# A two-layer mixer and mixture-of-experts trunk: expert tiles of 160 rows instead of 128, with the weights stationary in the first product

## The chip, the cores and the metric

The kernel runs on one core of a Trainium2 chip. The metric is the device time of one execution in microseconds (us). Before the change three executions took 2991.39, 2996.42 and 2984.74 us, with a median of 2991.39 us.

## What is computed

Two layers work on x of 1024 rows by 1024 columns. Each layer has a mixer (a large input projection, four kinds of token mixing, gates, an output projection, a layer norm), which the change leaves alone, and then a mixture of experts:

```python
def grouped_moe(x, w_router, b_router, w_e_in, w_e_out):
    probs = softmax(xt @ w_router + b_router)            # 16 experts in 4 groups
    # best group of each row, then the best two experts inside it
    order = jnp.argsort(flat_e)                          # the 2048 (row, expert) pairs by expert
    xs = xt[order // TOP_K]
    h = lax.ragged_dot(xs, w_e_in, group_sizes)          # 1024 -> 2 x 512
    h_gate, h_up = jnp.split(h, 2, axis=-1)
    y = lax.ragged_dot(silu(h_gate) * h_up, w_e_out, group_sizes)   # 512 -> 1024
    y = y * weight
    out = zeros.at[tok].add(y)
x = layer_norm(ALPHA * x + out)
```

Weights and activations are fp32. With the inputs of setup_inputs() the reference's router gives the 16 experts these numbers of rows: layer 0: 126, 123, 120, 139, 103, 113, 134, 118, 134, 143, 130, 163, 132, 115, 131, 124; layer 1: 133, 130, 113, 130, 106, 122, 125, 125, 133, 127, 106, 158, 148, 119, 136, 137.

## The kernel before

Every large product is made in fp16 from two parts: an operand is split into a scaled high part (ScalarE, a copy with a scale) and a low part (VectorE, `low_part`, line 1051), and three matmuls (high-high, high-low, low-high) add up in PSUM.

The expert stage of a layer works through tiles. A tile is up to 128 rows of one expert, so an expert with more than 128 rows takes two. The router part (lines 1408 to 1546) finds for each (row, expert) pair its tile and its place in it, by a running count over the experts; the inverse map (which row stands in place p of tile i) is a matmul of two one-hot tables, PLACE and PICK (line 2075), and VectorE writes it to `src_row` (line 1505). A second such matmul (line 2125) brings the routing weights to `row_wt`. VectorE also writes a table `tab` with the expert of each tile and the number of experts loaded up to each tile, which all engines read into registers. The number of tiles is data (`last`).

For each tile i:
- GpSimd gathers the tile's rows from DRAM by an indirect DMA into ROW (line 601) and, at the end, adds the result rows into y_sum in DRAM by an indirect DMA with add (line 618), each after a small copy of the indices (lines 607, 615).
- TensorE turns ROW with 8 fp32 transposes into PC (`transpose_rows`, line 1642), ScalarE and VectorE split it into ROWS (lines 932, 1564).
- `first_product` (line 2096): for each of 8 blocks of 128 inner elements, 3 part pairs and 2 halves, a matmul with the turned rows as the stationary 128x128 operand and 512 columns of the expert's matrix moving: 48 matmuls into PA. Gate is in one bank, up in the other, rows on the partitions.
- ScalarE takes silu of the gate (line 940), VectorE multiplies (line 1572), TensorE turns the result with 4 transposes (`transpose_hidden`, line 2104), and ScalarE and VectorE split it into HIDS (lines 936, 1568).
- `second_product` (line 2115): 4 x 3 x 2 = 24 matmuls of 512 columns into PB; ScalarE scales them by the routing weight into YROW (`store_rows`, line 947), after the scatter of the tile before has landed (line 946).

The expert's matrices (4 MB and 2 MB in fp32) come in 8 + 4 DMAs of 512 KB issued by SyncE (lines 531 and 537), into one buffer each, WEI and WEO; ScalarE and VectorE split each piece into EIS and EOS (lines 921 and 927, and 1051), one buffer each. A piece of WEI is loaded again once it was split (`ei_lo`); a piece of EIS is overwritten once the tile before has used it (`wei_used`). Loads and splits are skipped where the next tile has the same expert (`If(c1 < c2)`).

The order of TensorE's work is written out by hand:

```python
with pe.Fori(0, last) as i:
    c1, c2 = loads(pe, i), loads(pe, i + 1)
    first_product(i + 1, c2)
    transpose_rows(i + 2)
    second_product(i, c1)
    transpose_hidden(i + 1)
second_product(last, loads(pe, last))
```

One turn of this loop is called a step below. ScalarE's step (`act_step`, line 949) is: split the next expert's WEI, store_rows(i - 1), split hidden i, split WEO, silu(i + 1), split rows i + 2. VectorE follows in the same order (lines 1591 to 1599), GpSimd gathers tile i + 2 and then adds the rows of tile i - 1. After the last tile SyncE waits for all scatters (line 562) and reads y_sum back for the second layer norm (line 568).

Of the kernel before, what the change touches and what calls it, by code (L numbers as in the profile page):

```python
# [70 lines left out]
TILES = 2 * T // P + E  # L71
# [25 lines left out]
for _name, _width in (("ident", 128), ("ident_b", 64), ("causal_b", 64), ("rmask", 512), ("qdec", 256), ("kdec", 4), ("gtile", 2),  # L97
                      ("cos", 256), ("sin", 512), ("c_mid", 128), ("c_cum", 128), ("c_rest", 128), ("c_end", 2),
                      ("before_b", 64), ("ones_b", 64), ("ones", 16), ("thr", 8), ("iota128", 128), ("tokid", NT),
                      ("mhalf", 4)):  # L100
# [5 lines left out]
def trunk(nc, x, mem, w_in, b_in, w_mem_kv, hgrn_lb, hgrn_norm_g, w_branch, w_out, ln_g, ln_b,  # L106
          w_router, b_router, w_e_in, w_e_out, consts, chunk_mask, out):
    with ExitStack() as ctx:
# [18 lines left out]
        x1_rows = dram("x1_rows", [T + P, D])  # L127
        y_sum = dram("y_sum", [T + P, D])
# [61 lines left out]
        ROW = RA[:, 4 * T:5 * T]  # L190
        ROWS = RA[:, 6 * T:7 * T].bitcast(F16).rearrange("p (s n) -> p s n", s=2)
        EIS = XT[:, :].bitcast(F16).rearrange("p (s k n) -> p s k n", s=2, k=KD)
        EOS = W[1][:, 0:8, :].rearrange("p k n -> p (k n)").bitcast(F16).rearrange("p (s k n) -> p s k n", s=2, k=KF)
        YROW = WK[:, 2048:3072]
        src_row = BR[:, NT * P:NT * P + TILES].bitcast(U32)
        row_wt = BR[:, NT * P + TILES:NT * P + 2 * TILES]
        at_row = BR[:, NT * P + 2 * TILES:NT * P + 2 * TILES + 2].bitcast(U32)
        PICK = BR[:, 0:NT * P].bitcast(F16).rearrange("p (a s) -> p a s", a=2 * NT)
        PLACE = WK[:, T:2 * T].bitcast(F16).rearrange("p (a r) -> p a r", a=2 * NT)
        X1S = WK[:, 2 * T:3 * T].bitcast(F16).rearrange("p (s k q) -> p s k q", s=2, k=KD)  # L200
        HIDS = WK[:, 1024:1536].bitcast(F16).rearrange("p (s n) -> p s n", s=2)
# [36 lines left out]
        inv_a = sem("inv_a", 2)  # L238
        inv_mm = sem("inv_mm", 2)
        inv_ok = sem("inv_ok", 2)  # L240
# [109 lines left out]
        hid_tr = sem("hid_tr")  # L350
# [14 lines left out]
        passed = sem("passed")  # L365

# [65 lines left out]
        def _(sp):  # L432
# [47 lines left out]
            with sp.Fori(0, LAYERS) as l:  # L480
# [38 lines left out]

                sp.wait_ge(tab_ok, at(tab_ok, 1))  # L520
# [5 lines left out]
                def load_ei(i, before):  # L526
                    e = sp.value_load(tab[0:1, bass.ds(i, 1)], min_val=0, max_val=E - 1)
                    for k in range(KD):

                        sp.wait_ge(ei_lo, before * KD + (k + 1))  # L530
                        sp.dma_start(WEI[:, k, :], w_e_in[l, e, k * P:(k + 1) * P, :]).then_inc(wei_ld[k], 16)

                def load_eo(i, before):
                    e = sp.value_load(tab[0:1, bass.ds(i, 1)], min_val=0, max_val=E - 1)
                    for k in range(KF):
                        sp.wait_ge(eo_lo, before * KF + (k + 1))
                        sp.dma_start(WEO[:, k, :], w_e_out[l, e, k * P:(k + 1) * P, :]).then_inc(weo_ld[k], 16)


                with sp.If(loads(sp, 0) < loads(sp, 1)):  # L540
                    load_ei(1, e0 + 1)
                with sp.Fori(1, last) as i:

                    c0, c1, c2 = loads(sp, i - 1), loads(sp, i), loads(sp, i + 1)
                    with sp.If(c1 < c2):
                        load_ei(i + 1, c1)
                    with sp.If(c0 < c1):
                        load_eo(i, c0)
                c0, c1 = loads(sp, before_last), loads(sp, last)
                with sp.If(c0 < c1):  # L550
                    load_eo(last, c0)

                with sp.If(l < LAYERS - 1):
                    later = lambda s, n: NEXT * per[s.name] + n
                    load_unit(later, NEXT, 0)
                    sp.wait_ge(mt_st, 16)
                    sp.wait_ge(eo_lo, loads(sp, last) * KF + KF)
# [4 lines left out]
                sp.wait_ge(y_st, (g0 + last + 1) * 16)  # L562
# [11 lines left out]
        def _(pool):  # L574
# [13 lines left out]
            with pool.Fori(0, LAYERS) as l:  # L588
# [14 lines left out]

                def gather_tile(i):

                    pool.wait_ge(row_tr, g0 + i + l)
                    nc.gpsimd.tensor_copy(at_row[:, 0:1], src_row[:, bass.ds(i, 1)]).then_inc(at_src, 1)
                    pool.wait_ge(at_src, g0 + i + (l + 1))
                    pool.sem_inc(passed, 1)
                    gather(at_row[:, 0:1])  # L610

                def add_rows(i):

                    pool.wait_ge(y_ev, g0 + i + 2)
                    nc.gpsimd.tensor_copy(at_row[:, 1:2], src_row[:, bass.ds(i, 1)]).then_inc(at_dst, 1)  # L615
# [6 lines left out]
                pool.wait_ge(zero_st, 32)  # L622
                pool.wait_ge(inv_ok, at(inv_ok, 1))
                pool.sem_inc(passed, 1)
                gather(src_row[:, 0:1])
                pool.wait_ge(tab_ok, at(tab_ok, 1))
                pool.wait_ge(y_init, at(y_init, NT * 16))
# [6 lines left out]
                gather(src_row[:, 1:2])  # L634
                pool.wait_ge(row_tr, g0 + (l + 2))
                pool.sem_inc(passed, 1)
                gather(src_row[:, 2:3])
# [14 lines left out]
        def _(act):  # L652
# [52 lines left out]
            act.dma_start(x1_rows[T:T + P, :], zeros).then_inc(zero_st, 16)  # L705
            act.dma_start(y_sum[T:T + P, :], zeros).then_inc(zero_st, 16)
# [3 lines left out]
            with act.Fori(0, LAYERS) as l:  # L710
# [218 lines left out]
                def row_high(i):  # L929

                    act.wait_ge(row_tr, g0 + i + (l + 1))
                    nc.scalar.activation(ROWS[:, 0, :], flat(PC), ACT.Copy, scale=SX).then_inc(row_hi, 1)

                def hidden_high(i):
                    act.wait_ge(hid_tr, g0 + i + 1)
                    nc.scalar.activation(HIDS[:, 0, :], PD[:, 0, :], ACT.Copy, scale=SX).then_inc(hid_hi, 1)

                def silu(i):
                    act.wait_ge(wei_used, (g0 + i + 2) * KD)
                    nc.scalar.activation(WK[:, 0:FE], PA[:, 0, :], ACT.Silu, scale=UN).then_inc(hid_sil, 1)  # L940

                def store_rows(i, after=True):
                    act.wait_ge(weo_used, (g0 + i + 2) * KF)

                    if after:
                        act.wait_ge(y_st, (g0 + i) * 16)
# [1282 lines left out]
```

## Time and profile before

| | |
|---|---|
| runs | 2991.39, 2996.42, 2984.74 us |
| span of the profiled execution | 2985.5 us (its own time lies with the span; no other time of it is recorded) |
| TensorE matmuls busy | 2771.1 us, 93% |
| VectorE, ScalarE, GpSimd busy | 1536.7, 1176.3, 263.1 us |
| first products, second products (busy) | 510.8, 260.9 us |
| matmuls of the two | 2304 and 1152, which is 48 tiles of 48 and 24 |
| HBM traffic | 342.86 MB read, 56.63 MB written |

Busy time is the union of the recorded intervals of a group. A matmul's recorded duration includes its way through the array, so back-to-back matmuls overlap in the record; what a stream of them costs is the distance of their starts. PEld are the loads of the stationary operand. "DMA share" is the sum of the packets' times over 16 DMA engines and the length of the stretch, so that it can pass 1.

### The profile page before, as it was taken

Reading aid. Unit: us, or ns where it says so; the run is one execution under the profiler, and the core shown is the slowest. Engines: PE = TensorE matmul, PEld = TensorE weight load, DVE = VectorE, ACT = ScalarE, POOL = GpSimd, SP = SyncE. Lnnn points to the kernel's source line nnn. Section 1 sums busy time; section 2 is a strip of 40 time slices with the busy share of each in tenths; the row PEclk is TensorE's granted clock in tenths of the full one; section 3 lists DMA queues with packets and bytes.
Section 4 is the critical chain, followed back from the end, with each engine's and each line's share of the span. In section 5 each row is a group of like instructions: output and inputs, shape, how many; then the busy total and the mean of one; then the engine's idle time right before and its main releaser. Section 6 shows DMA issues by size and latency. Waiting matters only on the chain.

```text
span 2985.5 us, 47308 instructions
## 1 busy us (share of the span) xinstructions
PE 2771.1 (93%) x15812; PEld 1448.1 (49%) x15813; DVE 1536.7 (51%) x2439; ACT 1176.3 (39%) x1886; POOL 263.1 (9%) x224
## 2 busy tenths in 40 slices
PE   8998999999999599999789999999999995999993
PEld 5555554554444344545445555555544443444451
DVE  4334463343346676756544336634433456577763
ACT  3244413222232156656542443222222321476664
POOL 0000000000000023322200000000000000133320
PEclk9999999999999799999889999999999997999997
DMA  7200011111114379977731000011111154699974
GB/s 263 71 29 1 29 36 36 36 39 51 54 64 184 134 281 340 336 259 227 265 126 57 30 27 11 28 36 52 38 54 52 50 203 164 213 339 367 345 255 146
DMA packets 150842, 397.57 MB, mean 133 GB/s; under 512 B 13636, under 2 KB 58992, under 8 KB 149968
## 3 DMA queue, kind: packets, MB, share of 16 engines
q1 hardware_dynamic: 133040, 326.54, 30.1%
q0 software_dynamic: 14816, 54.12, 7.1%
q10 hardware_dynamic: 2816, 14.68, 1.3%
q8 instruction: 102, 1.67, 0.2%
q14 instruction: 68, 0.56, 0.1%
HBM read 342.86 MB, written 56.63 MB: 134 GB/s over the span
## 4 chain that ended last, share of the span: by engine, by line
PE 79%; DVE 6%; issue 5%; ACT 3%; DMA 3%; PEld 2%; DVEq 1%; ACTq 1%; PEldq 0%; SPq 0%; POOL 0%; POOLq 0%
PE PA L2096 15%; PE PA L1647 10%; PE PA L1648 10%; PE PA L1649 10%; PE PB L2115 8%; PE PC L1642 3%; PE PB L1649 3%; PE PB L1648 3%; PE PB L1647 3%; PE PD L1647 2%; PE PD L1649 1%; PE PD L1648 1%; DMA W<-in_w_in_dram 1%; DVE WK L1146 1%; PE PA L1775 1%
## 5 line engine op out<-in xcount | busy, mean ns | idle before, releaser
L2096 PE MATMUL PA<-XT,RA 128*128 128x512 f16 x2304 | 510.8, 382 | 7.5 <-DVE RA L1051 4.1
L1647 PE MATMUL PA<-XT,W 128*128 128x512 f16 x1216 | 462.0, 380 | 0.8 <-issue 0.8
L1648 PE MATMUL PA<-XT,W 128*128 128x512 f16 x1216 | 461.7, 380 | 0.0
L1649 PE MATMUL PA<-XT,W 128*128 128x512 f16 x1216 | 461.1, 379 | 0.0
L2096 PEld LDWEIGHTS PA<-XT,RA 128*128 128x128 f16 x2304 | 226.5, 99 | 273.9 <-issue 12.8
L1051 DVE SCALAR_TENSOR_TENSOR XT<-OT,XT 128x1024 f16<-128x1024 f32 x256 | 294.8, 1221 | 40.2 <-ACT XT L921 40.2
L845 ACT ACTIVATE WK<-PA,bT 128x512 f32<-128x512 f32 x128 | 88.0, 687 | 495.4 <-PE PA L1649 494.9
L1051 DVE SCALAR_TENSOR_TENSOR W<-W 128x512 f16<-128x512 f32 (+2 forms) x320 | 199.9, 661 | 133.7 <-ACT W L664 122.1
L2115 PE MATMUL PB<-W,WK 128*128 128x512 f16 x1152 | 260.9, 384 | 6.7 <-DVE W L1051 4.4
L921 ACT ACTIVATE XT<-OT 128x1024 f16<-128x1024 f32 x240 | 230.7, 1043 | 44.7 <-issue 41.8
L1302 DVE SCALAR_TENSOR_TENSOR MKV<-WK,PB 128x512 f32<-128x512 f32 x96 | 66.0, 688 | 339.0 <-PE PB L1649 339.0
L664 ACT ACTIVATE W<-W 128x512 f16<-128x512 f32 (+2 forms) x320 | 181.1, 601 | 137.4 <-DVE W L1051 87.3
L1649 PEld LDWEIGHTS PA<-XT,W 128*128 128x128 f16 x1216 | 119.1, 98 | 144.0 <-issue 0.8
L1647 PEld LDWEIGHTS PA<-XT,W 128*128 128x128 f16 x1216 | 120.6, 99 | 139.4 <-issue 3.0
L1648 PEld LDWEIGHTS PA<-XT,W 128*128 128x128 f16 x1216 | 119.0, 98 | 134.9
L2115 PEld LDWEIGHTS PB<-W,WK 128*128 128x128 f16 x1152 | 113.5, 99 | 136.0 <-issue 8.3
L1051 DVE SCALAR_TENSOR_TENSOR W<-RA,W 128x1024 f16<-128x1024 f32 x128 | 148.3, 1222 | 5.5 <-ACT W L927 5.5
L1647 PE MATMUL PA<-W,XT 128*128 128x512 f16 (+1 forms) x384 | 132.5, 345 | 2.6 <-issue 1.4
L618 POOL DMA_INDIRECT y_sum<-WK,BR x48 | 130.1, 2711 | 40.4 <-POOL BR L615 37.7
L1648 PE MATMUL PA<-W,XT 128*128 128x512 f16 (+1 forms) x384 | 132.2, 344 | 0.0
L1649 PE MATMUL PA<-W,XT 128*128 128x512 f16 (+1 forms) x384 | 132.2, 344 | 0.0
L598 POOL TENSOR_TENSOR st<-st,CO 128x4 f32<-128x4 f32 x16 | 16.2, 1012 | 1299.1 <-DVE st L1352 1299.1
(359 smaller groups left out, 4144.8 us busy)
## 6 DMA issues: line engine op xcount, KB each, us to landing
OT<-in_w_e_in_dram SPq DMA_DIRECT2D x256, 512.0 KB, 7.6
RA<-in_w_e_out_dram SPq DMA_DIRECT2D x128, 512.0 KB, 8.2
W<-in_w_in_dram SPq DMA_DIRECT2D x104, 512.0 KB, 4.5
W<-in_w_branch_dram SPq DMA_DIRECT2D x32, 256.0 KB, 4.7
W<-in_w_out_dram SPq DMA_DIRECT2D x16, 512.0 KB, 5.2
x_rows<-RC SPq DMA_DIRECT2D x16, 512.0 KB, 5.0
y_sum<-RC SPq DMA_DIRECT2D x16, 512.0 KB, 5.8
OT<-y_sum SPq DMA_DIRECT2D x16, 512.0 KB, 4.2
```

Source lines behind the costliest of these rows:

```text
L618: nc.gpsimd.indirect_dma_start(y_sum, bass.IndirectOffsetOnAxis(at_row[:, 1:2], 0), YROW, None, compute_op=ALU.add).then_inc(y_st, 16)
L664: nc.scalar.activation(WS[slot][:, k, 0, 0:n], W[slot][:, k + SPARE, 0:n], ACT.Copy, scale=SW).then_inc(w_hi, 1)
L845: nc.scalar.activation(TH[g % 2], PA[:, g % 2, :], ACT.Tanh, bias=bT[:, 6 + n * KD + d:7 + n * KD + d], scale=0.5 * UN).then_inc(g_sig, 1)
L921: nc.scalar.activation(EIS[:, 0, k, :], WEI[:, k, :], ACT.Copy, scale=SW).then_inc(ei_hi, 1)
L1051: return stt(dst, src, scale, high, ALU.mult, ALU.subtract)
L1302: stt(acc if place == 0 else ups, TH[g % 2], 1.0, up, ALU.add, ALU.mult).then_inc(g_mul, 1)
L1642: q = nc.tensor.transpose(flat(dst)[:, k * P:(k + 1) * P], src[:, k * P:(k + 1) * P], ident)
L1647: mm(dst, lhs(0), rhs(0), start=first, stop=False)
L1648: mm(dst, lhs(0), rhs(1), start=False, stop=False)
L1649: return mm(dst, lhs(1), rhs(0), start=False, stop=last)
L2096: q = mm(PA[:, half, :], ROWS[:, a, k * P:(k + 1) * P], EIS[:, b, k, half * HALF:(half + 1) * HALF], start=k == 0 and a + b == 0, stop=k = ...
L2115: q = mm(PB[:, half, :], HIDS[:, a, k * P:(k + 1) * P], EOS[:, b, k, half * HALF:(half + 1) * HALF], start=k == 0 and a + b == 0, stop=k = ...
```

## The change

Tiles have R = 160 rows: 128 (RM) and a rest of 32 (RR). The table of loads stays, the table of experts goes: SyncE loads the experts 1 to 15 in fixed order, each piece as soon as its buffer is free, in a loop that stands ahead of the wait for the router's table. The first product has a 128x128 block of the expert's matrix stationary and 160 turned rows moving, so its result comes out with the hidden index on the partitions and `transpose_hidden` goes. The second product has the first 128 hidden rows stationary as before, into PD, and the rest of 32 rows is a product of its own in four column groups of TensorE: group j writes partitions 32j to 32j+31 of YR and takes the quarter j of the 1024 columns. Gather and scatter get a second indirect DMA each, of 128 quarter rows of 1 KB. The router makes a second place table, PLACE_R, and its matmuls for the rest, also in four column groups. The shape of the buffers follows.

```diff
-TILES = 2 * T // P + E
+RM = P
+RR = 32
+R = RM + RR
+RQ = P // RR
+DQ = D // RQ
+TILES = 30
...
+                with sp.Fori(1, E) as e:
+                    for k in range(KD):
+                        sp.wait_ge(ei_lo, (e + e0) * KD + (k + 1))
+                        sp.dma_start(WEI[:, k, :], w_e_in[l, e, k * P:(k + 1) * P, :]).then_inc(wei_ld[k], 16)
+                    for k in range(KF):
+                        sp.wait_ge(eo_lo, (e + e0) * KF + (k + 1))
+                        sp.dma_start(WEO[:, k, :], w_e_out[l, e, k * P:(k + 1) * P, :]).then_inc(weo_ld[k], 16)
...
                     gather(at_row[:, 0:1])
+                    gather_rest(at_row[:, 1:2])
...
-                    nc.gpsimd.indirect_dma_start(y_sum, bass.IndirectOffsetOnAxis(at_row[:, 1:2], 0), YROW, None,
+                    nc.gpsimd.indirect_dma_start(y_sum, bass.IndirectOffsetOnAxis(at_row[:, 2:3], 0), YROW, None,
                                                  compute_op=ALU.add).then_inc(y_st, 16)
+                    nc.gpsimd.indirect_dma_start(y_quarters, bass.IndirectOffsetOnAxis(at_row[:, 3:4], 0), YROW_R, None,
+                                                 compute_op=ALU.add).then_inc(y_st, 16)
...
                 def row_high(i):
...
-                    nc.scalar.activation(ROWS[:, 0, :], flat(PC), ACT.Copy, scale=SX).then_inc(row_hi, 1)
+                    nc.scalar.activation(rest_rows(0), XR.rearrange("p (k r) -> p k r", k=KD), ACT.Copy, scale=SX)
+                    nc.scalar.activation(ROWS[:, 0, :, 0:RM], flat(PC).rearrange("p (k q) -> p k q", k=KD), ACT.Copy,
+                                         scale=SX).then_inc(row_hi, 1)
...
-                    nc.scalar.activation(YROW, flat(PB), ACT.Copy, scale=row_wt[:, bass.ds(i, 1)]).then_inc(y_ev, 1)
+                    nc.scalar.activation(YROW, flat(PD), ACT.Copy, scale=row_wt[:, 0, bass.ds(i, 1)])
+                    nc.scalar.activation(YROW_R, YR, ACT.Copy, scale=row_wt[:, 1, bass.ds(i, 1)]).then_inc(y_ev, 1)
...
+        def hid_gate(k):
+
+            return PA[:, k // 2, k % 2 * R:(k % 2 + 1) * R]
+
+        def hid_up(k):
+            return PA[:, k, 2 * R:3 * R] if k < 2 else PB[:, 0, (k - 2) * R:(k - 1) * R]
...
+                ts(rank_f, rank_f, -float(RM), None, ALU.add)
+                v.drain()
+                tt(PLACE_R, over(rank_f, RR), co("iota128")[:, 0:RR].unsqueeze(1).to_broadcast([P, 2 * NT, RR]), ALU.is_equal
+                   ).then_inc(inv_a, 1)
...
+                pe.wait_ge(inv_a, at(inv_a, 2))
+                for i in range(2 * NT):
+                    for j in range(RQ):
+                        q = mm(PC[j * RR:(j + 1) * RR, 1, 0:TILES], PLACE_R[:, i, :], PICK[:, i, 0:TILES], start=i == 0,
+                               stop=i == 2 * NT - 1)
+                q.then_inc(inv_mm, 1)
...
-                        for a, b in ((0, 0), (0, 1), (1, 0)):
-                            for half in range(2):
-                                q = mm(PA[:, half, :], ROWS[:, a, k * P:(k + 1) * P],
-                                       EIS[:, b, k, half * HALF:(half + 1) * HALF],
-                                       start=k == 0 and a + b == 0, stop=k == KD - 1 and a == 1)
+                        for b, dst in enumerate((hid_gate(0), hid_gate(2), hid_up(2), hid_gate(1), hid_gate(3), hid_up(3),
+                                                 hid_up(0), hid_up(1))):
+                            n = (0, 2, KF + 2, 1, 3, KF + 3, KF, KF + 1)[b]
+                            for s, x in ((0, 0), (0, 1), (1, 0)):
+                                q = mm(dst, EIS[:, s, k, n * P:(n + 1) * P], ROWS[:, x, k, :],
+                                       start=k == 0 and b < 3 and s + x == 0, stop=k == KD - 1 and s == 1,
+                                       skip_group_check=True)
...
+                def rest_product(i, ahead):
+                    if ahead:
+                        pe.wait_ge(row_lo, g0 + i + (l + 3))
+                    for k in range(KF):
+                        for a, b in ((0, 0), (0, 1), (1, 0)):
+                            for j in range(RQ):
+                                q = mm(YR[j * RR:(j + 1) * RR, :], HIDS[:, a, k, RM:R], EOS[:, b, k, j * DQ:(j + 1) * DQ],
                                        start=k == 0 and a + b == 0, stop=k == KF - 1 and a == 1)
                         q.then_inc(weo_used, 1)
...
                 with pe.Fori(0, last) as i:
                     c1, c2 = loads(pe, i), loads(pe, i + 1)
                     first_product(i + 1, c2)
+
+                    pe.wait_ge(y_ev, g0 + i + 1)
                     transpose_rows(i + 2)
                     second_product(i, c1)
-                    transpose_hidden(i + 1)
+                    rest_product(i, True)
                 second_product(last, loads(pe, last))
+                rest_product(last, False)
```

`transpose_rows` makes 8 transposes of ROW and 2 of the rest, ROW_R, whose 128 partitions hold the four quarters of 32 rows. `inv_ok` has a third step, and the first transposes wait for its second, the rest's `src_row`.

## Rows read from the trace of the kernel before

**Rows 1.** The page's first two parts: busy time, and 40 slices of the span

```profile
PE 2771.1 (93%) x15812; PEld 1448.1 (49%) x15813; DVE 1536.7 (51%) x2439; ACT 1176.3 (39%) x1886; POOL 263.1 (9%) x224
...
PEclk9999999999999799999889999999999997999997
DMA  7200011111114379977731000011111154699974
```

**Rows 2.** Windows over all engines: one step, and 50 us of layer 1

```profile
core 0: us, PE busy (x) PEld busy (x) DVE busy (x) ACT busy (x) POOL busy (x), PEclk, DMA share, GB/s
1120.40:1137.25 16.85, 16.85 (x87) 8.43 (x85) 8.81 (x9) 9.80 (x11) 3.00 (x4) 1.00 1.03 352
2650.00:2700.00 50.00, 50.00 (x251) 25.01 (x250) 43.21 (x41) 39.52 (x45) 21.11 (x12) 1.00 1.03 378
```

**Rows 3.** Timeline of TensorE, one step of layer 0 (start, duration, both us)

```profile
1103.55 10.52 PE L2096 MATMUL PA<-XT,RA 128*128 128x512 f16 x48
1113.91 1.04 PE L1642 MATMUL PC<-CO,RA 128*128 128x128 f32 x8
1114.78 5.34 PE L2115 MATMUL PB<-W,WK 128*128 128x512 f16 x24
1119.96 0.60 PE L2104 MATMUL PD<-CO,WK 128*128 128x128 f32 x4
```

**Rows 4.** Timelines: matmuls of 260 and of 16 columns, and in two column groups

```profile
102.40 0.27 PE L1647 MATMUL PA<-W,XT 128*128 128x260 f16 x1
102.51 0.27 PE L1648 MATMUL PA<-W,XT 128*128 128x260 f16 x1
...
1020.96 0.17 PE L1649 MATMUL PD<-WRS,WK 128*128 128x16 f16 x1
...
1021.04 0.17 PE L1649 MATMUL PD<-WRS,WK 128*128 128x16 f16 x1
...
166.92 1.09 PE L1821 MATMUL PD<-WK,MKV 128*64 128x128 f32 x16
```

**Rows 5.** DMA queues, 2650 to 2700 us: packets, MB, share of 16 engines

```profile
q1 hardware_dynamic: 4479, 16.29, 82.3%
q0 software_dynamic: 702, 2.61, 20.8%
```

**Rows 6.** Groups by line and shape: ScalarE and VectorE in the expert stage

```profile
L921 ACT ACTIVATE XT<-OT 128x1024 f16<-128x1024 f32 x240 | 230.7, 1043 | 44.7 <-issue 41.8 <-DMA OT<-in_w_e_in_dram 2.9
L927 ACT ACTIVATE W<-RA 128x1024 f16<-128x1024 f32 x120 | 117.3, 1052 | 1.5 <-DMA RA<-in_w_e_out_dram 1.2 <-issue 0.2
L1051 DVE SCALAR_TENSOR_TENSOR XT<-OT,XT 128x1024 f16<-128x1024 f32 x256 | 294.8, 1221 | 40.2 <-ACT XT L921 40.2
L947 ACT ACTIVATE WK<-PB,BR 128x1024 f32<-128x1024 f32 x48 | 53.0, 1103 | 117.4 <-DMA y_sum<-WK,BR 76.0 <-PE PB L2115 41.3
```

**Rows 7.** Timeline of layer 1: from one store_rows over its scatter to the next

```profile
2666.91 1.09 ACT L947 ACTIVATE WK<-PB,BR 128x1024 f32<-128x1024 f32 x1
...
2670.31 4.63 DVE L1051 SCALAR_TENSOR_TENSOR W<-RA,W 128x1024 f16<-128x1024 f32 x4
2670.65 5.76 POOL L618 DMA_INDIRECT y_sum<-WK,BR  x1 [0.82 <-POOL BR L615]
...
2684.27 1.12 ACT L947 ACTIVATE WK<-PB,BR 128x1024 f32<-128x1024 f32 x1 [0.44 <-DMA y_sum<-WK,BR]
```

**Rows 8.** Timeline from the router's inverse map to the first product, layer 0

```profile
1038.48 0.59 PE L2075 MATMUL PC<-BR,WK 128*128 128x32 f16 x16 [8.48 <-DVE BR L1496]
...
1040.25 1.08 POOL L601 DMA_INDIRECT RA<-x_rows,BR  x1 [330.58 <-DVE BR L1505]
...
1045.12 1.96 PE L1642 MATMUL PC<-CO,RA 128*128 128x128 f32 x8 [6.05 <-DMA RA<-x_rows,BR]
...
1047.69 1.46 PE L2125 MATMUL PD<-BR,WK 128*128 128x96 f16 x16 [0.60 <-DVEq L1545]
```

**Rows 9.** Timelines at the ends: second expert, last tiles of layer 0, end

```profile
1068.17 12.20 PE L2096 MATMUL PA<-XT,RA 128*128 128x512 f16 x48 [3.01 <-DVE XT L1051]
...
1461.93 8.10 PE L2115 MATMUL PB<-W,WK 128*128 128x512 f16 x24 [4.38 <-DVE W L1051]
...
2935.20 7.04 PE L2115 MATMUL PB<-W,WK 128*128 128x512 f16 x24 [2.25 <-DVE WK L1051]
...
2944.70 1.57 POOL L618 DMA_INDIRECT y_sum<-WK,BR  x1 [0.78 <-POOL BR L615]
2950.66 16.09 SPq L568 DMA_DIRECT2D OT<-y_sum  x8
```

More of the change, by code:

```diff
@@ L126, in trunk @@
         mem_t = dram("mem_t", [P, 2 * KD * N_MEM], F16)
[L127 to L128 removed]
+        x1_rows = dram("x1_rows", [T + R, D])
+        y_sum = dram("y_sum", [T + R, D])
         keep_rate = dram("keep_rate", [LAYERS, BW])
@@ L524, in _ @@
                 g0 = sp.value_load(tab[0:1, TILES + 1:TILES + 2], min_val=0, max_val=TILES)
[L526 to L551, printed above, removed]
                 with sp.If(l < LAYERS - 1):
@@ L556, in _ @@
                     sp.wait_ge(mt_st, 16)
-                    sp.wait_ge(eo_lo, loads(sp, last) * KF + KF)
+                    sp.wait_ge(eo_lo, (E + 1) * KF)
                     sp.dma_start(RA[:, 0:KD * N_MEM].bitcast(F16), mem_t).then_inc(mt_ld, 16)
@@ L560, in _ @@
                     load_unit(later, NEXT, 1)
-                sp.wait_ge(y_st, (g0 + last + 1) * 16)
+                sp.wait_ge(y_st, (g0 + last + 1) * 32)
                 sp.sem_inc(passed, 1)
@@ L704, in _ @@
             act.wait_ge(zero_ok, 1)
-            act.dma_start(x1_rows[T:T + P, :], zeros).then_inc(zero_st, 16)
-            act.dma_start(y_sum[T:T + P, :], zeros).then_inc(zero_st, 16)
+            for rows in (x1_rows, y_sum):
+                act.dma_start(rows[T:T + P, :], zeros).then_inc(zero_st, 16)
+                act.dma_start(rows[T + P:T + R, :], zeros[0:RR, :]).then_inc(zero_st, 16)
             bias_columns(first)
@@ L2081, in _, with transpose_rows @@
                 g0 = pe.value_load(tab[0:1, TILES + 1:TILES + 2], min_val=0, max_val=TILES)
-                def transpose_rows(i, first=False):
-                    pe.wait_ge(row_ld, (g0 + i) * 16 + (l + 1) * 16)
-                    if not first:
+                def transpose_rows(i, lead=False):
+                    pe.wait_ge(row_ld, (g0 + i) * 32 + (l + 1) * 32)
+                    if not lead:
                         pe.wait_ge(row_lo, g0 + i + l)
-                    transposes(PC, ROW, 8).then_inc(row_tr, 1)
@@ L2090, in first_product @@
-                def first_product(i, c):
+                    transposes(PC, ROW, 8)
+                    for b in range(2):
+                        q = nc.tensor.transpose(XR.rearrange("p (j b r) -> p j b r", j=RQ, b=2)[:, :, b, :], ROW_R[:, b * P:(b + 1) * P], ident)
+                    q.then_inc(row_tr, 1)
+                def first_product(i, c, lead=False):
                     pe.wait_ge(row_lo, g0 + i + (l + 1))
+                    if not lead:
+                        pe.wait_ge(hid_ok, g0 + i)
@@ L2114, in second_product @@
                             for half in range(2):
-                                q = mm(PB[:, half, :], HIDS[:, a, k * P:(k + 1) * P],
-                                       EOS[:, b, k, half * HALF:(half + 1) * HALF],
+                                mm(PD[:, half, :], HIDS[:, a, k, 0:RM], EOS[:, b, k, half * HALF:(half + 1) * HALF],
+                                   start=k == 0 and a + b == 0, stop=k == KF - 1 and a == 1)
+                def rest_product(i, ahead):
[5 more added lines that the diff above has]
+                                q = mm(YR[j * RR:(j + 1) * RR, :], HIDS[:, a, k, RM:R], EOS[:, b, k, j * DQ:(j + 1) * DQ],
                                        start=k == 0 and a + b == 0, stop=k == KF - 1 and a == 1)
                         q.then_inc(weo_used, 1)
-                pe.wait_ge(inv_ok, at(inv_ok, 1))
+                pe.wait_ge(inv_ok, at(inv_ok, 2))
                 transpose_rows(0, True)
-                pe.wait_ge(inv_a, at(inv_a, 2))
+                pe.wait_ge(inv_a, at(inv_a, 3))
                 for i in range(2 * NT):
-                    q = mm(PD[:, 1, 0:3 * TILES], PLACE[:, i, :], PICK[:, i, TILES:4 * TILES], start=i == 0,
+                    q = mm(PD[:, 0, 0:3 * TILES], PLACE[:, i, :], PICK[:, i, TILES:4 * TILES], start=i == 0,
                            stop=i == 2 * NT - 1)
+                for i in range(2 * NT):
+                    for j in range(RQ):
+                        q = mm(PD[j * RR:(j + 1) * RR, 1, 0:3 * TILES], PLACE_R[:, i, :], PICK[:, i, TILES:4 * TILES],
+                               start=i == 0, stop=i == 2 * NT - 1)
                 q.then_inc(inv_mm, 1)
-                first_product(0, loads(pe, 0))
+                first_product(0, loads(pe, 0), True)
                 transpose_rows(1)
-                transpose_hidden(0)
                 with pe.Fori(0, last) as i:
```

120 lines of the change are left out of this document (67 added, 53 removed).

## The prediction

> **What bounds the kernel now.** I read the page's first parts first: TensorE is busy 93% of the span at a granted clock near full in all slices [rows 1]. The expert stages are the two stretches in which the DMA line rises to 6 to 9 tenths as well. Then the windows: in one expert step TensorE is busy 16.85 of 16.85 us at a clock of 1.00, VectorE and ScalarE at most 43.2 and 39.5 of 50 us, while the DMA share is 1.03 in both windows [rows 2]. So TensorE sets the pace of the expert stage, with DMA close behind wherever new experts follow each other. The timeline gives the inside of a step [rows 3]: first product from 1103.55 to 1113.91 (10.36 us, 48 matmuls, 215.8 ns each), 8 transposes to 1114.78 (0.87 us, 109 ns each), second product to 1119.96 (5.18 us, 24 at 215.8 ns), 4 transposes to 1120.40 (0.44 us). The stage holds 48 such steps: 48 x 16.85 = 808.8 us, 27% of the span.
>
> **How many steps are left.** A count over 128 rounded up gives 24 tiles in each layer from the reference's row counts, which are the 48 of the trace. Over 160 it gives 17 in layer 0 (only the expert with 163 rows needs two) and 16 in layer 1: 33 steps.
>
> **The new step on TensorE.** The first product becomes 8 x 8 x 3 = 192 matmuls of 160 columns, each with a load of its own. Streams with such loads run at 110 ns apart for 260 columns, at 26.7 ns for 16 (three matmuls in 0.08 us) [rows 4], and at 215.8 for 512 [rows 3]. 110 and 215.8 lie on 2.4 columns per ns plus about 2 ns. For 160 columns that makes 69 ns. The bounds are 67 (the stream alone) and 98 ns (the recorded length of one load, if none of it hid). I take 69, since the 16-column row shows that a full 128x128 fp16 load fits in under 27 ns: 192 x 69.2 = 13.3 us, against 10.36. The second product stays 5.18 us. The transposes go from 12 to 10: 1.09 us. The rest product is 4 x 3 x 4 = 48 matmuls of 256 columns in four column groups. The trace has two groups of 64 columns: 16 fp32 matmuls of 128 columns start within 1.09 - 0.27 = 0.82 us, 55 ns apart [rows 4], half of the 109 ns that the full-width fp32 transposes of as many columns take. 256 fp16 columns take about 109 ns alone, so four groups side by side give 27 ns each and 1.3 us; two by two 2.6 us; one after the other 5.2 us. Less than the 26.7 ns of the smallest pitch isn't to be had. I take 1.3. Sum: 13.3 + 5.18 + 1.09 + 1.3 = 20.87 us.
>
> **The Trainium skill against it.** The row of 16 columns says that loads are hidden. The Trainium skill, page TensorE: Matmul & The Clock Gate, section Back-to-back issue gap, says that in a sustained stream of loads and matmuls both set the distance, 81 ns at 128 columns and 131 ns at 512. By a straight line between them an estimate for 160 columns is 85 ns, and the step would be 3.0 us longer. Its 131 ns already disagrees with the 215.8 ns here [rows 3].
>
> **The new step elsewhere.** DMA: 16.29 MB took 82.3% of 50 us and the indirect queue's 2.61 MB 20.8% [rows 5], so 2.53 and 3.98 us per MB. An expert is 6.29 MB, 15.9 us. Gather and scatter of 128 full rows and 128 quarter rows are 1.31 MB instead of 1.05, 5.2 us. That is 21.1 us of engine time, and as the share reaches 1.03 [rows 2], 20.5 us of a step that now always brings a new expert. Only 0.4 us under TensorE. ScalarE: 8 x 0.96 + 4 x 0.97 for the experts [rows 6], 1.1 + 0.45 us to store, and by size about 1.5, 0.75 and 0.7 us for rows, silu and hidden: 16.1 us. VectorE: 12 x 1.15 us plus about 3.5: 17.3 us [rows 6]. Both hide under 20.9. The new wait for y_ev ahead of the transposes has row gathers, second and rest products queued behind it; ScalarE passes that store before it reaches silu of the same turn, hence it costs nothing unless the store is late (below). The rest's wait for row_lo ends 4 to 5 us after the first product, and second_product covers 5.2 us of that. For mode changes, the small DMA lead and jitter I add 0.4 us (bounds 0 and 0.8). Step: 21.3 us. 33 x 21.3 = 702.9, so the stage loses **105.9 us**.
>
> **Start.** The rest's inverse map is 64 more matmuls behind PLACE_R (about 0.9 us on VectorE), of which at 27 to 55 ns each 1.7 to 3.5 us; the chain from the first map (1038.48) over gather and transposes (1045.12) to the weights' map (1047.69) is serial [rows 8]. The rest's gather is issued some 1.5 us later than the main one, 2 more slow transposes add 0.5, the split of the rest 0.9, and the weights' 64 matmuls are in part beside it. I take +3 us a layer (bounds 1 and 6): **+6**. VectorE's table work that is dropped lies off this chain. The loads of expert 1 now start ahead of the router, but the first wait, 3.01 us [rows 9], is for splits that need EIS free, not for data. It becomes 4.5 us in both layers, because row splits are longer; the 1.7 us by which the first product there was paced (12.20 against 10.52) goes as a piece now lasts 1.66 us against VectorE's 1.15. Layer 1 had no such change of expert at its second tile: 0 in layer 0, +4.5 in layer 1. At the end both layers wait about 4.7 us for the last expert's split; layer 0 had 4.38 and 2.76 of pacing, layer 1 2.25 and 1.7 [rows 9]: -2.4 and +0.8. Together **+2.7** with the rounding.
>
> **Tail.** store_rows gets a second part of about 0.45 us and a second scatter of 1.57 us to issue before the 4.4 us of landing to the read back [rows 9]: +2 a layer, **+4**.
>
> **Sum.** -105.9 + 6 + 2.7 + 4 = -93.2 us. On the profiled execution's 2985.5 that is 2892.3; its time lies 5.9 under the median of 2991.39, so 2898 for the median, 3.1% less. In general the time is 2195 + 33 x step.
>
> **Rivals.** (a) The step is set by data, at 22 to 23.5 us. For: DMA has only 0.4 us of room, and the scatter cycle is long: from one store (2666.91) to the next, which waited for the landing (2684.27), 17.4 us, 5.76 of it a scatter issue that stretched over VectorE's block of 4.63 us [rows 7]; such waits add up to 76.0 us before [rows 6]. With 0.45 more for the store and a second issue at 1.6 us the cycle is 19.4, with one at 5.76 it is 23.6. Against: the second issue falls behind VectorE's block, and ScalarE has some 4 us of slack. Time 2921 to 2971, middle 2938: 24%. (b) The column groups run two by two, 2.6 us: step 22.6, 2941: 5%. (c) Loads show in part at 160 columns, halfway between 69 and 98 ns: 84 ns, 2.8 us a step, 2990, no gain: 4%. The skill's 85 ns would come to nearly the same. (d) Slower: the four column groups don't run side by side, and the rest costs 48 x 109 = 5.2 us: step 25.2, 2195 + 831.6 = 3027, 1.2% slower. It decides from a step of 24.1 us on, that is when the 48 matmuls take 4.1 us, 85 ns each. Against it stands the 55 ns of two groups. The Trainium skill, page TensorEngine Tiling (Array Packing), section Restrictions, says that column tiling turns the fast weight load off; no row here shows fp16 loads of 32 columns. (d) is also the case in which the change doesn't do what it says: 6%. Another stall of over 3 us in each step, such as TensorE held at the new y_ev wait: 2%, slower too.
>
> **Chances.** Forecast, step 20.9 to 21.9: 59%; (a) 24%, (b) 5%, (c) 4%, (d) 6%, the last 2%. A measurement of this kernel can tell 0.5% (15 us) from no change. Faster: 0.88; same: 0.04; slower: 0.08. The range goes down to a step of 20.87 with start and tail at their low bounds, 2874, and up through most of (a), to 2950; the top of (a), (c), (d) and the last, under 2 in 10, are left out.
>
> **What would show it.** First product of 192 matmuls in 13.3 us; transposes 10 in 1.1; the rest's 48 within 1.3 to 1.6 us; starts of first products 21.3 us apart, TensorE busy throughout, 33 of them; DMA share at 1.0 in the whole stage; the first of them about 3 us later after the router. Wrong would be: gaps of TensorE ended by ScalarE's or VectorE's splits behind an expert DMA or behind y_sum (a), a rest product of 2.6 or 5 us (b, d), a first product over 14 us (c).

## The result and the profile after

The changed kernel takes 3059.0 us (median of four executions, 3055.3 to 3067.9) against 2992.1: a ratio of 1.0225, with a 95% interval of 1.0203 to 1.0247. It is 2.2% slower. The forecast was 2898 us with a range of 2874 to 2950, so the time lies above the range and moved the other way. The profiled execution's span grew from 2985.5 to 3057.1 us, by 71.6.

The page's first two parts of the changed kernel:

```profile
PE 2716.3 (89%) x21082; PEld 1684.8 (55%) x21083; DVE 1537.1 (50%) x2458; ACT 1175.2 (38%) x1894; POOL 255.3 (8%) x232
...
PEclk9999999999999798999888999999999997999986
DMA  7200011111125567786831000011111346677785
```

TensorE has 55 us less busy time than in [rows 1], in a span that is 72 us longer. The DMA line lies at 5 to 8 in the expert stages where it went up to 9 before. So TensorE waits, and not because the DMA engines are full. Three windows of layer 0 in the changed kernel (the columns are those of [rows 2]):

```profile
1150.00:1200.00 50.00, 45.43 (x540) 38.77 (x537) 32.68 (x32) 29.30 (x33) 12.89 (x12) 0.92 0.75 258
1300.00:1350.00 50.00, 38.92 (x441) 32.26 (x439) 30.36 (x31) 26.65 (x30) 10.15 (x10) 0.90 0.85 303
1400.00:1450.00 50.00, 46.44 (x606) 39.39 (x605) 30.35 (x31) 29.27 (x34) 17.04 (x12) 1.00 0.60 195
```

In the first two, a DMA share of 0.75 and 0.85 stands beside a TensorE that is idle for 4.6 and 11.1 of 50 us, where [rows 2] had 1.03 and none. The third lies after the expert with two tiles; its 3.6 idle microseconds are turns of the loop (below). The groups of the page name who waits for whom:

```profile
L2135 PE MATMUL PA<-RC,XT 128*128 128x160 f16 x4752 | 457.9, 244 | 134.8 <-DVE XT L1072 129.0
...
L1072 DVE SCALAR_TENSOR_TENSOR XT<-OT,XT 128x1024 f16<-128x1024 f32 x256 | 309.1, 1224 | 191.6 <-ACT XT L937 185.1
L937 ACT ACTIVATE XT<-OT 128x1024 f16<-128x1024 f32 x240 | 248.9, 1054 | 236.1 <-DMA OT<-in_w_e_in_dram 227.0
```

The first product waits 129.0 us for VectorE's split, that one 185.1 us for ScalarE's, and that one 227.0 us for DMAs of the in-matrix; in [rows 6] ScalarE waited 2.9 us for them. The steps (from one rest product to the next) are 22.7, 23.2, 32.3, 24.9, 30.2, 24.5, 30.5, 26.9, 28.4, 29.2 us in layer 0 up to the expert with two tiles, then three of 22.6, then 23.6, 31.8 and a last one of 13.8. In layer 1, where no expert has two, all but the first two and the last are 24.8 to 32.1.

Why the pieces come late can be read in one such cycle, told by the timeline of the changed kernel (start, duration, engine; line 545 loads the in-matrix, 548 the out-matrix; 937 splits the first, 943 the second; 1072 is VectorE's low part):

```profile
1147.35 10.05 DVE L1072 SCALAR_TENSOR_TENSOR XT<-OT,XT 128x1024 f16<-128x1024 f32 x8 [8.81 <-ACT XT L937]
...
1158.03 3.89 ACT L943 ACTIVATE W<-RA 128x1024 f16<-128x1024 f32 x4
...
1160.56 3.68 SPq L548 DMA_DIRECT2D RA<-in_w_e_out_dram  x4
1164.82 4.39 SPq L545 DMA_DIRECT2D OT<-in_w_e_in_dram  x8
1172.36 1.06 ACT L937 ACTIVATE XT<-OT 128x1024 f16<-128x1024 f32 x1 [4.99 <-DMA OT<-in_w_e_in_dram]
...
1182.85 1.06 ACT L937 ACTIVATE XT<-OT 128x1024 f16<-128x1024 f32 x1 [0.18 <-DMA OT<-in_w_e_in_dram]
1185.79 3.89 ACT L943 ACTIVATE W<-RA 128x1024 f16<-128x1024 f32 x4
```

All 8 in-matrix DMAs go out together at 1164.82, right behind the 4 of the out-matrix, although VectorE had freed the WEI buffer by 1157.4 (its block of 8 low parts starts at 1147.35 and ends 10.05 us later). The out-matrix DMAs before them waited for the split of WEO. Then 7.5 us pass until the first piece can be split (1172.36), and another 11.5 until the last has been (1183.91). store_rows and the hidden split follow on ScalarE, and only then comes the next split of WEO, which lets the next pair of loads go: 1185.79 against 1158.03 for the first of the two blocks. This is a cycle of 27.8 us in which each link waits for the one before. Up to the expert with two tiles eight such cycles follow each other in layer 0, of 27.5 to 28.0 us, and TensorE has to follow them. SyncE's own waits (sum, count, the longest) in the changed kernel, from 1060 to 1450 us:

```profile
SPq L548 <- DVE W L1072: 245.5, 48, 23.9
SPq L545 <- DVE XT L1072: 32.5, 16, 12.5
```

And in the kernel before, from 1050 to 1470 us:

```profile
SPq L531 <- DVE XT L1051: 112.5, 80, 21.7
SPq L537 <- DVE W L1051: 90.0, 43, 11.5
```

After, the queue stands for the split of WEO (548) and hardly ever for that of WEI. The cause is visible in the diff: the loop issues the in-matrix of e, then the out-matrix of e, then the in-matrix of e+1. The out-matrix of e waits until WEO of e-1 has been split, and the in-matrix of e+1 stands behind it, although its own buffer is free. Before, `load_ei(i + 1)` stood ahead of `load_eo(i)`: the in-matrix ran one expert ahead.

TensorE's own work came out as forecast. The timeline of the changed kernel in a step after the expert with two tiles, where no data was missing:

```profile
1427.25 1.04 PE L1667 MATMUL PC<-CO,RC 128*128 128x128 f32 x8
1428.12 0.38 PE L2121 MATMUL PB<-CO,RC 128*128 128x128 f32 x2
1428.34 5.34 PE L2148 MATMUL PD<-W,WK 128*128 128x512 f16 x24
1433.61 1.49 PE L2158 MATMUL PB<-W,WK 128*32 128x256 f16 x48
1436.60 0.59 PE L2135 MATMUL PA<-RC,XT 128*128 128x160 f16 x6 [1.49 <-issue]
```

Ten transposes take 1.09 us, and the record of the 48 matmuls in four column groups is 1.49 us long. Then TensorE stands still for another 1.49 us at the turn of the loop, with every piece of data there. In [rows 3] the first product follows the last transposes without a break.

### The profile page after: what moved, and what is told of

Read it like the earlier page. It is cut to its first block, busy times and chain, and to the rows that moved or that the text cites. A ratio compares the mean times of both kernels' runs of the same rounds, so it can differ in the third digit from the quotient of the medians.

```text
span 3057.1 us, 55882 instructions
## 1 busy us (share of the span) xinstructions
PE 2716.3 (89%) x21082; PEld 1684.8 (55%) x21083; DVE 1537.1 (50%) x2458; ACT 1175.2 (38%) x1894; POOL 255.3 (8%) x232
## 3 DMA queue, kind: packets, MB, share of 16 engines
q1 hardware_dynamic: 133040, 326.54, 29.2%
## 4 chain that ended last, share of the span: by engine, by line
PE 59%; DMA 13%; issue 8%; DVE 6%; ACT 5%; SPq 3%; PEld 2%; DVEq 2%; ACTq 1%; PEldq 0%; POOL 0%; POOLq 0%
DMA OT<-in_w_e_in_dram 10%; PE PA L1672 10%; PE PA L1673 10%; PE PA L1674 10%; PE PA L2135 3%; PE PB L1674 3%; PE PB L1672 3%; PE PB L1673 3%; PE PC L1667 2%; SPq L545 2%; DVE W L1072 2%; PE PD L1672 2%; PE PD L1674 1%; PE PD L1673 1%; PE PB L2135 1%
## 5 line engine op out<-in xcount | busy, mean ns | idle before, releaser
L2135 PE MATMUL PA<-RC,XT 128*128 128x160 f16 x4752 | 457.9, 244 | 134.8 <-DVE XT L1072 129.0
L2135 PEld LDWEIGHTS PA<-RC,XT 128*128 128x128 f16 x4752 | 375.0, 104 | 144.9 <-DVE XT L1072 138.1
L1072 DVE SCALAR_TENSOR_TENSOR XT<-OT,XT 128x1024 f16<-128x1024 f32 x256 | 309.1, 1224 | 191.6 <-ACT XT L937 185.1
L937 ACT ACTIVATE XT<-OT 128x1024 f16<-128x1024 f32 x240 | 248.9, 1054 | 236.1 <-DMA OT<-in_w_e_in_dram 227.0
L2135 PE MATMUL PB<-RC,XT 128*128 128x160 f16 x1584 | 210.3, 245 | 0.0
L2148 PE MATMUL PD<-W,WK 128*128 128x512 f16 x792 | 180.8, 386 | 10.7 <-DVE W L1072 10.7
L2135 PEld LDWEIGHTS PB<-RC,XT 128*128 128x128 f16 x1584 | 136.2, 104 | 0.0
L2148 PEld LDWEIGHTS PD<-W,WK 128*128 128x128 f16 x792 | 78.5, 99 | 100.6 <-DVE W L1072 11.2
```

What stands on the lines that cost most here:

```text
L937: nc.scalar.activation(EIS[:, 0, k, :], WEI[:, k, :], ACT.Copy, scale=SW).then_inc(ei_hi, 1)
L1072: return stt(dst, src, scale, high, ALU.mult, ALU.subtract)
L2135: q = mm(dst, EIS[:, s, k, n * P:(n + 1) * P], ROWS[:, x, k, :], start=k == 0 and b < 3 and s + x == 0, stop=k == KD - 1 and s == 1, skip_ ...
L2148: mm(PD[:, half, :], HIDS[:, a, k, 0:RM], EOS[:, b, k, half * HALF:(half + 1) * HALF], start=k == 0 and a + b == 0, stop=k == KF - 1 and a ...
```

## The experiments

Every ratio is to the kernel before, run beside the experiment (median 2993.1 us for e1, e2, e4 and e5, 2995.1 for e3, e6 and e7).

### The order of the loads

**e1_in_ahead** changes only SyncE's loop (load_in and load_out stand for its two inner loops, as they were):

```diff
+                load_in(1)
-                with sp.Fori(1, E) as e:
-                    load_in(e)
-                    load_out(e)
+                with sp.Fori(1, E - 1) as e:
+                    load_in(e + 1)
+                    load_out(e)
+                load_out(E - 1)
```

> The changed kernel with only SyncE's order of expert loads different: the in-matrix of expert e+1 ahead of the out-matrix of expert e, where the change has the out-matrix of e ahead of the in-matrix of e+1. Same bytes, same products. Theory A (order): in the change the pieces of WEI are free early in a step but stand in the queue behind the wait for WEO's split, late in the step. With the order turned no step waits for data; steps come 22.6 us apart, as the three steps of the changed kernel's layer 0 do that follow the expert with two tiles (1388.39, 1410.97, 1433.61), the DMA share rises towards 0.9 and the time falls by about 109 us, to 2940 to 2960. Theory B (transfers as such: the bytes of an expert, the latency of a landing or the longer scatter don't fit into the shorter stage): the steps stay at 24 to 30 us with TensorE waiting for splits behind DMAs, and the time stays above 3030.

Measured: 2926.4 us, ratio 0.9782 (95% interval 0.9756 to 0.9808). The profiled execution has a span of 2935.1, 122.0 less than the changed kernel's, and every step in both layers but the short last one is 22.59 to 22.65 us. From the first to the last rest product layer 0 takes 54.9 us less than in the changed kernel and layer 1 67.6, which is the whole 122. Two windows of layer 1:

```profile
2650.00:2700.00 50.00, 45.63 (x597) 38.98 (x598) 38.69 (x40) 35.91 (x42) 23.52 (x12) 1.00 0.98 330
2700.00:2750.00 50.00, 47.03 (x620) 40.37 (x618) 38.47 (x39) 35.52 (x43) 27.18 (x13) 1.00 0.98 336
```

The same bytes now move at a share of 0.98, and the granted clock is back at 1.00. SyncE's waits are turned round as well: from 1060 to 1450 us it waits 239.6 us for the split of WEI and 55.2 for that of WEO. Theory A holds, B falls: the transfers fit. The time is somewhat below the range that I gave (2940 to 2960); the profiled execution, 2936.7 us, was the slowest of the four, and the fall of 122 us in the spans is nearer to the 109 expected.

**e2_before_out_first** makes the same exchange the other way round, in the kernel before:

```diff
+                    with sp.If(c0 < c1):
+                        load_eo(i, c0)
                     with sp.If(c1 < c2):
                         load_ei(i + 1, c1)
-                    with sp.If(c0 < c1):
-                        load_eo(i, c0)
```

> The kernel before with only the order of its two conditional loads in SyncE's loop turned: out-matrix of tile i first, then in-matrix of tile i+1, which is the change's order. Theory A (order): the 15 or so steps that follow an expert with one tile wait for data as in the change, each by up to 8 us; experts with two tiles give the lead back; the time rises by 50 to 120 us, to 3040 to 3110. Theory B: the order makes no difference where the tiles are of 128 rows, 2992 within 10 us.

Measured: 3050.0 us, ratio 1.0207 (1.0177 to 1.0236). Six steps of the 48 are much longer than 16.85 us, two in layer 0 (27.2 and 27.7) and four in layer 1 (27.5, 25.0, 26.8, 28.0). Their excess over 16.85 sums to 61 us, as much as the span grew (59.8). The first of them:

```profile
1095.73 3.69 SPq L537 DMA_DIRECT2D RA<-in_w_e_out_dram  x4
1096.82 1.04 PE L1642 MATMUL PC<-CO,RA 128*128 128x128 f32 x8
1100.63 5.52 SPq L531 DMA_DIRECT2D OT<-in_w_e_in_dram  x8
1109.34 1.06 ACT L921 ACTIVATE XT<-OT 128x1024 f16<-128x1024 f32 x1 [10.42 <-DMA OT<-in_w_e_in_dram]
```

It is the picture of the changed kernel. With 128-row tiles it shows in 6 steps only, fewer than I took (15). By the row counts they are the steps with the first product of an expert before which two experts in a row have one tile each: experts 3 and 6 of layer 0, and 6, 7, 8 and 11 of layer 1. Only expert 2 of layer 0, at the start of the stage, fits this and isn't late. An expert with two tiles gives the queue 33.7 us for one load. In the changed kernel nearly every expert has one tile, so nearly every step is hit. In the kernel before, the order alone costs nearly as much as the whole change did (59.8 against 71.6 us in the spans).

**e3_in_ahead_late** is e1 with the loads behind the wait for the router's table, as in the kernel before:

```diff
                 g0 = sp.value_load(tab[0:1, TILES + 1:TILES + 2], min_val=0, max_val=TILES)
+                load_in(1)
+                with sp.Fori(1, E - 1) as e:
+                    load_in(e + 1)
+                    load_out(e)
+                load_out(E - 1)
```

> e1_in_ahead with the whole chain of expert loads behind the wait for the router's table, as before the change. The prediction has it that the first new expert waits for splits and not for data. Then the time is e1_in_ahead's within 6 us, the second step's first product waits some 4 us for VectorE in both. Rival: the loads that start before the table give a lead on which the later steps live; then the time rises by 10 us or more, with waits behind DMAs in the first steps.

Measured: 2933.9 us, ratio 0.9805 (0.9771 to 0.9838), which overlaps e1's interval. The medians are 7.5 us apart where I took up to 6, but the spans of the profiled executions differ the other way (2930.7 against 2935.1). The steps are 22.6 in both, and the first product of the second tile waits 4.11 us for VectorE in both, so the later steps don't live on the early start. In layer 0 the first rest product starts 2.7 us later (1096.30 against 1093.60), but 2.4 of it are there already at the router's first inverse map (1042.55 against 1040.14), which needs no expert's data. What is left, 0.3 us, is no more than the same stretch differs between executions (in layer 1 it is 0.2 the other way). No gain from the early start is shown.

### The turn of the loop

**e4_long_last** starts from e1. The second product takes the k that it is to do, with its waits ahead of k = 0, and its last k comes behind the rest product:

```diff
+                def out_products(i, c, ahead):
+                    second_product(i, c, range(KF - 1))
+                    pe.wait_ge(eo_lo, c * KF + KF)
+                    rest_product(i, ahead)
+                    second_product(i, c, range(KF - 1, KF)).then_inc(weo_used, 1)
...
-                    second_product(i, c1)
-                    rest_product(i, True)
...
+                    out_products(i, c1, True)
```

> e1_in_ahead, and the last 6 of the second product's 24 matmuls moved behind the 48 short ones of the rest. Theory C (loop turn): the 1.49 us in which TensorE stands still between the rest product and the next first product is the loop's turn with its two register reads (seen from 1434.8 to 1436.2), no longer hidden since the 48 matmuls before it, 27 ns apart, leave no backlog. With 6 matmuls of 216 ns last, 1.3 us of it are hidden: steps of 21.2 us, 40 to 48 us less than e1_in_ahead. Theory D (mode switch): the gap belongs to going from four column groups to the full array; it then stands between the rest and those 6 matmuls, and the time is e1_in_ahead's within 8 us. A step near 21 us also tests the DMA bound of 20.5 us of the prediction.

Measured: 2893.5 us, ratio 0.9686 (0.9656 to 0.9715): 33 us less than e1 in the medians and 46 in the spans, where I took 40 to 48. The steps are 21.4 us instead of 22.6, which makes 34 us over both stages; the other 12 of the spans lie outside them, where the two kernels hardly differ (e4's profiled execution was its fastest, e1's its slowest).

```profile
1173.75 1.49 PE L2168 MATMUL PB<-W,WK 128*32 128x256 f16 x48
...
1175.18 1.47 PE L2157 MATMUL PD<-W,WK 128*128 128x512 f16 x6
1176.82 0.59 PE L2143 MATMUL PA<-RC,XT 128*128 128x160 f16 x6 [0.17 <-issue]
```

The six full-width matmuls follow the column groups at once. In the trace the 48 start as 12 sets of four, the sets 109 ns apart and the four of a set within 10 ns. The last set starts at 1174.96, so it is done with by 1175.07, and the full-width matmuls start at 1175.18: this change of mode costs 0.1 us. The change into the column groups costs 0.1 us too (the last full-width start is 1173.44, 216 ns more are 1173.66, against 1173.75). D falls. What is left at the turn is 1.64 us less the 6 x 216 ns of the matmuls, 0.35 us.

**e5_one_read** starts from e1 too:

```diff
-                    c1, c2 = loads(pe, i), loads(pe, i + 1)
-                    first_product(i + 1, c2)
+                    first_product(i + 1, loads(pe, i + 1))
...
-                    second_product(i, c1)
+                    second_product(i, loads(pe, i))
```

> e1_in_ahead, and of the two register reads at the loop's top the one for the second product moved to just ahead of it, where 10 transposes are queued. Theory C (loop turn): the gap falls from 1.49 to about 0.7 us, the time by 20 to 28 us against e1_in_ahead. Theory D (mode switch): the gap and the time stay (within 8 us).

Measured: 2910.4 us, ratio 0.9727 (0.9701 to 0.9754): 16 us less than e1 in the medians, 22 in the spans (2935.1 and 2913.3), where I took 20 to 28. The idle time at the turn falls from 1.49 to 0.64 us, and the steps to 21.8, so one read at the turn is worth 0.84 us in a step. There are 29 full steps in the two stages, 24 us; the last step of each gets longer (17.35 against 15.40, and 14.95 against 14.23), which takes 2.7 of it back. In e1 the trace puts this idle time down to VectorE's split of the first piece, but that was done by 1185.0, and the first product starts at 1187.11. The changed kernel's trace has the two reads of TensorE's sequencer (minimum, median and maximum ns, first and last start) in the gap:

```profile
L425 PEldq TENSOR_LOAD <-tab x2: 305/306/308, 1434.8 to 1435.6; - x2
```

They start at 1434.8, when the last of the 48 short matmuls starts, 0.8 us apart.

**e6_both** joins the two edits.

> e4_long_last and e5_one_read together. In e4_long_last 0.35 us of the loop's turn still show (6 matmuls of 216 ns take 1.29 us, the next first product comes 1.64 us after their first). With one register read at the turn the 1.3 us cover it: steps 21.05 to 21.1 us instead of 21.42, 10 to 13 us less than e4_long_last, about 2881. If the turn's rest is no matter of reads, the steps stay at 21.4. If transfers set a floor above 21.05 us (DMA share was 1.03 in e4_long_last), TensorE shows waits for splits and the steps stay at 21.4 too.

Measured: 2889.2 us, ratio 0.9645 (0.9608 to 0.9682), the fastest complete kernel: 3.5% faster than the one before. The steps are 21.1 us, as expected. The median is 4 us under e4's and the span 2, where I took 10 to 13; the intervals of the two ratios overlap, so that the gain over e4 shows in the steps and not yet in the whole time.

```profile
1150.00:1200.00 50.00, 50.00 (x638) 40.45 (x636) 37.45 (x40) 35.54 (x42) 31.87 (x18) 1.00 1.03 358
```

TensorE is busy for all 50 us again, with the DMA share at 1.03 beside it.

### The floor under TensorE

**e7_third** is e6 with one of the three part pairs in the first product; both low-part products are left out of it, so its hidden values have fp16 precision only.

```diff
-                            for s, x in ((0, 0), (0, 1), (1, 0)):
+                            for s, x in ((0, 0),):
...
-                                       start=k == 0 and b < 3 and s + x == 0, stop=k == KD - 1 and s == 1,
+                                       start=k == 0 and b < 3 and s + x == 0, stop=k == KD - 1,
```

> e6_both with one of the three part pairs in the first product (64 of 192 matmuls; the low parts are left out of it), so that TensorE needs only 12 us of a step. What remains is the floor of the others. If it is DMA, as the prediction's term of 20.5 us has it, the steps are 20 to 21 us at a share of 1.03, and the time 10 to 30 us under e6_both. If the step without TensorE is ScalarE's and VectorE's (16.1 and 17.3 us by the prediction), they are 17.5 to 19 us and the time 70 to 110 us less. If it is the cycle of store, scatter and landing, they are above 21 us and the time no less than e6_both's.

Measured: 2809.4 us in two executions (2802.2 and 2816.6). In the middle of the stage the steps are 20.1 us, six in a row in layer 0 (the columns are those of [rows 2], one window of each layer):

```profile
1150.00:1200.00 50.00, 36.67 (x382) 25.25 (x370) 43.17 (x42) 37.27 (x42) 13.94 (x12) 0.93 1.04 381
2600.00:2650.00 50.00, 36.49 (x362) 24.37 (x354) 43.19 (x42) 37.24 (x43) 13.93 (x12) 0.92 1.04 382
```

The share is at 1.04 and ScalarE waits for in-matrix DMAs (36 times, 33.9 us, from 1100 to 1300 us). So the floor is DMA's, 1.0 us under e6's step. The total fell by 80 us and not by 10 to 30: my sum took every step to be at the floor, but most of the first steps of a layer and of those after the two-tile expert take 15.5 to 19.9 us. And in layer 0 the first rest product comes 18.2 us earlier (1074.09 against 1092.33), since the two first products ahead of it are short; in layer 1 it is much the same.

## Why the prediction was wrong, point by point

**What failed: "The new step elsewhere", with the order of the queue.** The forecast compared sums: 20.5 us of DMA against 20.87 of TensorE. It took a piece of WEI to be loaded again as soon as it was free; the description of the change says the same, and that is wrong for this loop. The issue order was never followed past the two waits. The prediction weighed what is queued behind the new y_ev wait on TensorE, but not what is queued behind eo_lo on SyncE. In the changed order the in-matrix of e+1 stands behind the out-matrix of e, and that one behind the split of WEO of e-1, which in a step comes after ScalarE's 8 in-matrix splits, store and hidden split. e1 and e2 show that this alone is worth 122 us in the new kernel and 60 in the old one. Of the measured loss of 71.6 us in the spans, nothing remains without it: e1 is 50 us faster than before in the spans (67 in the medians).

**What was mis-sized: the margin of 0.4 us a step.** The margin named mode changes, DMA lead and jitter, and gave the turn of the loop nothing. Measured in e1: 22.64 - 20.87 = 1.77 us. Of it 1.49 are recorded idle time at the turn of the loop, which e4, e5 and e6 take away piece by piece (21.42, 21.79, 21.08). The 0.2 us that e6 keeps over 20.87 is as much as the two changes of mode cost in e4's trace. The step as written would have given 2195 + 33 x 22.64 = 2942 with the right order; e1 took 2923 to 2937. Before, this turn cost nothing: the reads of the table lay under the second product, whose 24 matmuls run 5.34 us from 1131.63, as the kernel before shows (the sequencer's rows of line 403, 1130 to 1138 us):

```profile
L403 PEldq TENSOR_LOAD <-tab x2: 305/309/313, 1134.3 to 1135.1; - x2
```

A run of 48 short matmuls, 1.3 us in all, leaves the sequencer no such time ahead.

**The steps and the products: right.** 33 tiles. The first product takes 13.29 us in e4 (1176.82 to 1190.11), 69.2 ns a matmul, as forecast. The 85 ns at 160 columns, the estimate from the Trainium skill's figures (page TensorE: Matmul & The Clock Gate, section Back-to-back issue gap), is not what runs here show. The column groups run four side by side: 12 sets of four, 109 ns apart, are 1.3 us, as forecast; the 1.49 us end with the last one's record of 0.27 us. So rivals (b), two by two, and (d), one after the other, fall, and (c), loads that show at 160 columns, falls by the 69.2 ns. ScalarE's new pieces are 0.70 us (silu), 0.73 (hidden), 1.40 (rows) and 1.56 (store), against 0.75, 0.7, 1.5 and 1.55.

**DMA's 20.5 us: right in size** (20.1 at a share of 1.04, e7), and no bound in this kernel. Rival (a), data as the bound, came nearest: its sign, gaps of TensorE ended by splits behind an expert DMA, is what the trace shows. But its mechanism, throughput or the scatter's cycle, was not what happened, since with the order turned no step of e1 waits for either; and it gave 22 to 23.5 us a step where 24 to 32 were measured.

**Start and tail.** The first product of layer 0 starts 1.4 us later (1052.10 against 1050.67), where +3 was taken, and 1.1 of this is there already at the first inverse map (1039.55 against 1038.48). From that map to the first product it is 0.4 us longer in layer 0 and 0.5 in layer 1, so the start was taken too dear. From the end of layer 0's stage to the start of layer 1's it is 8.3 us longer (1066.6 against 1058.3), but e1 and e3 to e7, which differ from the changed kernel there in the loads of the experts at most, have 1059.1 to 1067.4: most of the 8.3 can be the spread between executions. From the last product to the end it is 1.9 us longer (+2 was taken).

**The waits at both ends of a stage: partly mis-sized.** The first wait for the splits is 4.1 us, as against 4.5. The prediction then let the first product behind it run at full pace. It takes 15.8 us instead of 13.3 in both layers, since the granted clock is 0.50 for its first 3.2 us (the columns are those of [rows 2]):

```profile
1070.79:1074.00 3.21, 3.21 (x25) 3.21 (x26) 3.21 (x3) 3.21 (x5) 0.00 (x0) 0.50 0.78 250
```

At the end of a stage 4.7 us in all were taken for the last expert's splits. In e1's layer 1 the last second product waits 5.34 us and then takes 7.46 us instead of 5.34.

## What to carry to other kernels

SyncE's queue of loads behaved here like an engine with a program of its own: a load waited for everything ahead of it. When its loop is rewritten, write down for each wait what stands behind it, and place it in the step of the engine that releases it; sums of bytes and busy times say nothing about it. And where the end of a loop body is changed from long instructions to short ones, the turn of the loop, with its register reads and waits, comes out of hiding: end the body with long instructions, or read the registers where there is a backlog.

## What the runs showed of the hardware that I had not expected

Four column groups of 32 with 256 moving columns start within 10 ns of each other, and the next four come 109 ns later, as long as one full-width matmul of 256 columns takes by the prediction's 2.4 columns per ns; their loads add nothing to that. Going from the full array to column groups and back cost 0.1 us each way in e4. A register read costs TensorE's sequencer about 0.8 us of issue (0.3 us for the load itself; e5 gained 0.84 us a step by moving one), and in these runs it showed only where nothing long was queued. After a pause of 2.1 us for data TensorE of the changed kernel runs at half its pace for a while (below): the 12 matmuls of 160 columns from 1175.20 to 1176.80 are 133 ns apart where 69.2 is usual, which is the 1.2 GHz level. The granted clock over the first two windows above is 0.92 and 0.90. No run separated the clock from the waits, but it didn't set the pace of the eight cycles of layer 0: in each of them ScalarE has done the silu and the row splits, which hang on TensorE, and then still waits 5.0 to 10.4 us for the next in-matrix (4.99 in the timeline above).

The first product of the changed kernel, after the pause in its timeline:

```profile
1174.73 0.68 PE L2135 MATMUL PA<-RC,XT 128*128 128x160 f16 x6 [2.09 <-DVE XT L1072]
1175.20 0.61 PE L2135 MATMUL PB<-RC,XT 128*128 128x160 f16 x3
1175.60 1.01 PE L2135 MATMUL PA<-RC,XT 128*128 128x160 f16 x6
1176.40 0.61 PE L2135 MATMUL PB<-RC,XT 128*128 128x160 f16 x3
1176.80 1.81 PE L2135 MATMUL PA<-RC,XT 128*128 128x160 f16 x12
```
